# Tile 0's sparse heads: the gates go into the turning products, the branches add in PSUM, ScalarE copies the result

**Profile.** How to read it: one execution, slowest core, us unless ns; L and a number is a source line. 1 busy time by engine, 2 the same in 40 slices (tenths; PEclk the granted TensorE clock), 3 DMA queues, 4 the chain that set the end, 5 groups by cost and what they waited for, 6 DMA issues and landing times. The chain is left out here.

```text
span 2196.1 us, 17150 instructions
## 1 busy us (share of the span) xinstructions
PE 1508.8 (69%) x5298; PEld 870.1 (40%) x5298; DVE 1455.5 (66%) x3168; ACT 327.8 (15%) x782; POOL 987.3 (45%) x1058
## 2 busy tenths in 40 slices
PE   8988600377656448875772887656657656899998
PEld 7446600233225235432541553244433222476453
DVE  1246799888687865789788478877878676344101
ACT  1220100011111110111211011111320000123111
POOL 0001477677655555676455567753455453000000
PEclk9989855699876679996765999867668777999999
DMA  7335999999999999999999999999989999774672
GB/s 267 77 124 201 400 407 410 403 409 408 380 403 396 405 405 376 407 410 398 404 400 404 402 393 408 392 400 389 367 323 402 400 398 400 286 275 154 231 266 97
DMA packets 268532, 761.67 MB, mean 347 GB/s; under 512 B 21310, under 2 KB 46605, under 8 KB 267802
## 3 DMA queue, kind: packets, MB, share of 16 engines
q0 software_dynamic: 147456, 536.94, 62.3%
q1 hardware_dynamic: 120986, 223.64, 28.5%
HBM read 757.88 MB, written 2.62 MB: 346 GB/s over the span
## 5 line engine op out<-in xcount | busy, mean ns | idle before, releaser
L945 POOL DMA_INDIRECT ROWS<-in_peer_u,IDX x512 | 483.0, 943 | 436.5 <-DVE ROWS L990 285.9
L990 DVE SCALAR_TENSOR_TENSOR ROWS<-ROWS,XP 128x1024 f32<-128x1024 f32 x512 | 607.6, 1218 | 49.9 <-DMA ROWS<-in_peer_u,IDX 42.4
L945 POOL DMA_INDIRECT ROWS<-in_peer_v,IDX x512 | 490.4, 958 | 310.5 <-DVE XP L994 113.2
L994 DVE SCALAR_TENSOR_TENSOR XP<-ROWS,GATE,XP 128x1024 f32<-128x1024 f32 x316 | 406.2, 1285 | 196.4 <-DMA ROWS<-in_peer_v,IDX 192.2
L291 PE MATMUL bank<-ROWS,DG 128*128 128x512 f32 x774 | 367.5, 631 | 94.0 <-DMA ROWS<-in_peer_v,IDX 88.4
L291 PE MATMUL bank<-ring,XT 128*128 128x512 f32 (+6 forms) x912 | 389.9, 585 | 58.7 <-DMA ring<-in_ffn_w_up 30.6
L291 PEld LDWEIGHTS bank<-ring,XT 128*128 128x128 f32 x912 | 183.8, 213 | 245.3 <-issue 175.5
L291 PEld LDWEIGHTS bank<-ROWS,DG 128*128 128x128 f32 x774 | 152.9, 203 | 301.4 <-issue 174.9
L291 PE MATMUL bank<-XT,ring 128*128 128x128 f32 (+2 forms) x1504 | 202.6, 300 | 38.1 <-DMA ring<-in_w_in 19.6
L291 PEld LDWEIGHTS bank<-XT,ring 128*128 128x128 f32 (+1 forms) x1504 | 194.6, 204 | 50.6 <-DMA ring<-in_w_in 20.6
L390 POOL TENSOR_TENSOR stat<-stat,CN 128x1 f32<-128x1 f32 x5 | 2.7, 550 | 306.2 <-DVE stat L1870 132.4
(11 more groups left out here) (408 smaller groups left out, 1504.1 us busy)
## 6 DMA issues: line engine op xcount, KB each, us to landing
ring<-in_peer_w_q SPq DMA_DIRECT2D x16, 2048.0 KB, 19.0
ring<-in_ple_w_gate SPq DMA_DIRECT2D x9, 2048.0 KB, 19.1
ring<-in_ffn_w_gate SPq DMA_DIRECT2D x8, 2048.0 KB, 22.2
ring<-in_ffn_w_up SPq DMA_DIRECT2D x7, 2048.0 KB, 19.5
ring<-in_a_w_in SPq DMA_DIRECT2D x6, 2048.0 KB, 10.3
ring<-in_w_in SPq DMA_DIRECT2D x6, 2048.0 KB, 26.2
ring<-in_ffn_w_down SPq DMA_DIRECT2D x6, 2048.0 KB, 30.1
ROWS<-in_peer_u,IDX POOLq DMA_INDIRECT x512, 12.8
```

Of the source, the lines that this page charges most:

```text
L945: G.indirect_dma_start(ROWBUF[slot(n, c)][:, :], None, tables[table], bass.IndirectOffsetOnAxis(IDX[:, tt, c:c + 1], axis=0)).then_inc(row ...
L990: V.scalar_tensor_tensor(row, row, 1.0, XP[:, :], ALU.mult, ALU.mult, accum_out=ACTV[:, tt, c:c + 1]).then_inc(row_used, 1)
L994: V.scalar_tensor_tensor(XP[:, :], row, gate, XP[:, :], ALU.mult, ALU.add).then_inc(row_used, 1)
```

**Old kernel.**

| what | value |
| --- | --- |
| time, median of 3 | 2199.07 us (2198.22 to 2199.23) |
| the profiled execution | 2197.84 us, its span 2196.1 us |
| TensorE busy | 1508.8 us (69%) |
| VectorE busy | 1455.5 us (66%) |
| ScalarE busy | 327.8 us (15%) |
| DMA, mean over the span | 347 GB/s |
| granted TensorE clock, mean | 0.818 |

**Task.**

```python
    def block_fn(c):
        ...
        p_c = masked_softmax(s_c, dist_c >= 0)
        o_c = jnp.einsum('bhgqn,bnhd->bqhgd', p_c.astype(vc.dtype), vc)
        ...
        o_s = jnp.einsum('bhgqk,bhqnkd->bqhgd', p_s.astype(v_sel.dtype), v_sel)
        ...
        p_w = masked_softmax(s_w, mask_w)
        o_w = jnp.einsum('bhgqk,bkhd->bqhgd', p_w.astype(vwc.dtype), vwc)
        return gc[..., 0:1] * o_c + gc[..., 1:2] * o_s + gc[..., 2:3] * o_w
```

**Change tried.** It acts on tile 0 alone (`early`). VectorE's gate over the sum of a head moves ahead of the maximum of the next head; ScalarE spreads each of its three columns onto a diagonal (`GD`). TensorE multiplies the probabilities with these diagonals in place of transposing them, so that they come out turned and weighted; the three branches are then added in one PSUM group, and ScalarE copies the sum to `Y`. VectorE's scaling (`MIXO`) and its sum over branches go, and with them its last round of two rows (nine rounds in place of ten). Before the turns of each head TensorE makes one product of the identity with 512 columns of constants.

```diff
-            MIXO = [sb(f"MIXO{i}", [P, 3, HD], F32, st) for i in range(2)]
+            early = tt == 0
+            if early:
+                GD = [[sb(f"GD{i}{k}", [P, P], F32, st) for k in range(3)] for i in range(2)]
+            else:
+                MIXO = [sb(f"MIXO{i}", [P, 3, HD], F32, st) for i in range(2)]
...
             @block.tensor
...
                         h = i - 1
+                        if early:
+                            keep_warm_in_bank(f"warm{h}", 1)
+                            pe.wait_ge(*nth("gate_diag", 3 * h + 3))
                         pe.wait_ge(*nth("probs_ready", h + 1))
...
+                        if early:
+                            mul(b[:, 0:P], p[:, 0:P], GD[h % 2][1][:, :], True, True)
+                            mul(b[0:nc, T:T + P], p[:, 2 * n:2 * n + nc], GD[h % 2][0][:, :], True, True).then_inc(bank_ready(f"ts{h}"), 1)
+                        else:
...
+                        if early:
+                            last = mul(b[:, 0:P], p[:, n:n + P], GD[h % 2][2][:, :], True, True)
+                        else:
...
+                        if early:
+                            mul(o(0), PTS[h % 2][:, 0, :], VS[:, 0, 0, v], True, False)
+                            mul(o(0), PTS[h % 2][:, 1, :], VS[:, 1, 0, v], False, False)
+                            mul(o(0), PTC[h % 2][:, :], VCMP[0:nc, g, :], False, True).then_inc(bank_ready(f"o{h}"), 1)
+                            continue
...
             @block.scalar
-                for i in range(NH + 1):
+                for i in range(NH + 2 if early else NH + 1):
+                    if early and 1 <= i <= NH:
+                        h = i - 1
+                        A.wait_ge(*nth("gate_factor", h + 1))
+                        for k in range(3):
+                            A.activation(GD[h % 2][k][:, :], ident, ACT.Copy, scale=FC[:, h, k:k + 1]).then_inc(*tick("gate_diag"))
...
+                    if early and i >= 2:
+                        h = i - 2
+                        A.wait_ge(bank_ready(f"o{h}"), turn(f"o{h}"))
+                        copy(A, Y[:, tt, h * HD:(h + 1) * HD], result(f"o{h}")[:, 0:HD]).then_inc(bank_free(f"o{h}"), 1)
...
             @block.vector
-                for i in range(NH + 2):
+                def gate_factor(h):
+
+                    V.wait_ge(*nth("probs_ready", h + 1))
+                    V.reciprocal(FC[:, h, :], SM[:, h, :]).then_inc(*tick("dve_step"))
+                    V.wait_ge(*now("dve_step"))
+                    V.tensor_tensor(FC[:, h, :], FC[:, h, :], NG[:, h, :], ALU.mult).then_inc(*tick("gate_factor" if early else "dve_step"))
+
+                for i in range(NH + 1 if early else NH + 2):
                     gather_some(2)
+                    if early and i >= 1:
+                        gate_factor(i - 1)
...
+                    if early:
+                        continue
```

More of the change, by code:

```diff
@@ L2450, in _ @@
                             PE.wait_ge(bank_free(f"ts{h}"), turn(f"ts{h}") - 1)
-                        for j in range(tt + 1):
-                            tr(b[:, j * P:(j + 1) * P], p[:, j * P:(j + 1) * P], ident)
-                        tr(b[0:nc, T:T + P], p[:, 2 * n:2 * n + nc], ident).then_inc(bank_ready(f"ts{h}"), 1)
+                        if early:
+                            mul(b[:, 0:P], p[:, 0:P], GD[h % 2][1][:, :], True, True)
+                            mul(b[0:nc, T:T + P], p[:, 2 * n:2 * n + nc], GD[h % 2][0][:, :], True, True).then_inc(bank_ready(f"ts{h}"), 1)
+                        else:
+                            for j in range(tt + 1):
+                                tr(b[:, j * P:(j + 1) * P], p[:, j * P:(j + 1) * P], ident)
+                            tr(b[0:nc, T:T + P], p[:, 2 * n:2 * n + nc], ident).then_inc(bank_ready(f"ts{h}"), 1)
                         b = job(f"tw{h}")
@@ L2456, in _ @@
                             PE.wait_ge(bank_free(f"tw{h}"), turn(f"tw{h}") - 1)
-                        for j in range(tt + 1):
-                            last = tr(b[:, j * P:(j + 1) * P], p[:, n + j * P:n + (j + 1) * P], ident)
+                        if early:
+                            last = mul(b[:, 0:P], p[:, n:n + P], GD[h % 2][2][:, :], True, True)
+                        else:
+                            for j in range(tt + 1):
+                                last = tr(b[:, j * P:(j + 1) * P], p[:, n + j * P:n + (j + 1) * P], ident)
                         last.then_inc(bank_ready(f"tw{h}"), 1)
@@ L2489, in _ @@
                             ins.then_inc(*tick("probs_ready" if x == 2 else "act_step"))
-                    if i >= 1:
+                    if 1 <= i <= NH:
                         h = i - 1
@@ L2499, in _ @@
                             take_window(A, h)
+                    if early and i >= 2:
+                        h = i - 2
+                        A.wait_ge(bank_ready(f"o{h}"), turn(f"o{h}"))
+                        copy(A, Y[:, tt, h * HD:(h + 1) * HD], result(f"o{h}")[:, 0:HD]).then_inc(bank_free(f"o{h}"), 1)
                     act_last_input(i)
+                if early:
+                    for h in range(NH):
+                        A.wait_ge(bank_free(f"o{h}"), turn(f"o{h}"))
             @block.vector
             def _(dve):
-                for i in range(NH + 2):
+                def gate_factor(h):
[4 more added lines that the diff above has]
+                for i in range(NH + 1 if early else NH + 2):
                     gather_some(2)
+                    if early and i >= 1:
+                        gate_factor(i - 1)
                     if i < NH:
@@ L2529, in _ @@
                             take_window(V, h)
[L2530 to L2533, removed]
+                        gate_factor(h)
                         V.wait_ge(*now("dve_step"))
```

**Forecast.** It took VectorE to set the pace in the heads and full DMA later. The phase ending about 4.4 us sooner, less 2.3 us for two rows left over, nets about 2 us: 2197.5 us, range 2193.5 to 2206.

**After the run.** Slower: a run takes 1.3% more time than it did.

The changed kernel takes 2226.01 us (median of 8 runs, 2215.37 to 2232.13), against 2197.66 us for the kernel before beside it: a ratio of 1.0133, 95% interval 1.0113 to 1.0152. It is slower by 28 us.

What follows compares the result with a forecast made beforehand.

Steps and rivals of the forecast that it cites:

- end 4.4 us sooner: End of tile 0's heads: 5.4 us of VectorE work removed, an estimated 3 us wait added, two heads' rounds one shorter.
- VectorE sets the pace in the heads: Tile 0's heads: VectorE busy 11.37 of 12 us, DMA only 265 GB/s; rows freed sooner bring the full-DMA stretch forward.
- 0.68 us a head: VectorE's scaling and sum over branches in tile 0's heads, removed by the change: 5.4 us over eight heads.
- I expect the denser stream to lift the clock after two or three heads.: TensorE in tile 0's heads: granted clock rises from 0.50, at a cost of about 1 us.
- The case of a clock that stays low: Heads: clock stays 0.50, TensorE sets the round, heads grow some 10 us, to 2209 us; slower by over 0.2%: chance 0.2.
- The new round would be 6 us at the low clock: TensorE's round per head at 0.50: 3.77 us packed work, plus true products for turns and a constant product, about 1.6.
- A round of about 3.1 us at the full clock: TensorE's round per head in tile 0 at full clock, against 3.46 us for VectorE.
- VectorE's wait at the end of the heads: End of the phase: VectorE waits an estimated 3 us for the last head's diagonals, turns, products and copy.
- The two rows left over for later: Expert rows after the heads, 18 done there in place of 20: 1.14 us of VectorE each, 2.3 us.
- The rival: Heads: the new order of waits, not TensorE's in-order work at 0.50, sets the 7.26 us round; no chance given.

**Why the prediction was wrong.**

The forecast was 2197.5 us, at most 2206; the changed kernel took 2226. The main cause of the 28 us: the change adds TensorE work to a stretch in which TensorE, at a granted clock of 0.50, had no room, and so TensorE took over the round of a head. It was 4.14 us with VectorE setting it and became 7.26 us with TensorE packed; the heads grew by 22.4 us (39.21 to 61.65), where the prediction had them end 4.4 us sooner; 2.4 of the 22.4 come from a later first turning, nearly all the rest from the longer rounds. Taking out the constant product alone brought the kernel from 2226.0 to 2211.5 us, taking out the products with diagonals as well (plain transpositions, the gates left out) to 2203.7, and putting back the two expert rows that the change moves out of the heads to 2197.8, level with before. Each of these steps is known to some 4 us, as the ratios' intervals are near 0.2% either way; the traces, where the heads shrink by 15.2 and then 6.3 us and the stretch from the output projection's first sum to the last expert row by 3.0, agree there. Elsewhere single profiled executions differ by microseconds where no edit acts: the heads began between 1563.3 and 1569.1 us, and what follows the gather took 327.9 us without the constant product and 318.9 to 321.7 in all other kernels.

- **VectorE sets the pace in the heads, so each row freed sooner there brings the later, full stretch forward.** True of the kernel before, but it gave little room to gain: VectorE's round was 4.14 us and TensorE's packed work 3.77, so at the clock of 0.50 TensorE allowed at most 0.37 us a head, whatever VectorE was spared. The prediction had both numbers and still booked 0.68 us a head, counting on a higher clock. With TensorE's extra work removed the rounds averaged 4.04 us.
- **"I expect the denser stream to lift the clock after two or three heads."** This is the step that failed. The clock stayed at 0.50 through all the heads of the changed kernel, with TensorE's records filling 11.39 of 12 us, and the round there was 7.26 us. The case of a clock that stays low was named as the way to a slower kernel, and it is what happened.
- **"The new round would be 6 us at the low clock": 7.26.** The constant product was taken as 1.6 us and takes 2.37, of which 0.30 is TensorE's wait for the product's own end (the helper frees the bank only then). Three products with diagonals take 1.81 us where three transpositions took 0.70, so 1.11 more; the forecast 6 less 3.77 and 1.6 leaves 0.6 for that. Both terms were too small: 3.77, 2.37 and 1.11 are 7.25. So even the slow case, 2209 us, was 17 us too low.
- **A round of about 3.1 us at the full clock: 4.17.** With a run-up of constant products ahead of the heads the first heads ran at 1.00, and their rounds were still 4.17 us, next to the 4.14 of the kernel before at 0.50. So the low clock makes the loss (7.26 against 4.17 us), but the full one would have brought no gain: the added work eats up all that it gives.
- **VectorE's wait at the end of the heads, an estimated 3 us: 10.64**, since TensorE was far behind it; 5.77 with TensorE's extra work removed.
- **The two rows left over for later, 2.3 us of VectorE: 3.7 to 4.1.** In all five kernels with the two rows displaced, the stretch from the first sum of the output projection to the last expert row is 260.4 to 260.8 us; before it is 256.75, and with the rows put back 257.64. The rows go to where the DMA is already full: two blocks of 128x1024 float32 are 1.05 MB, by estimate 2.6 us at the 399 GB/s that the DMA moved from 1700 to 1875 us, next to the 3.0 us that putting them back gave. What makes up the rest isn't settled.

The rival, that the new chain of waits (VectorE's factors, ScalarE's diagonals, TensorE, ScalarE's copy) sets the round, is mostly out: TensorE shows no gap in 16 us without the constant product, and ScalarE's diagonals lie ready before they are wanted. It is left with the 2.4 us at the first head, and with 0.47 us in every second round of the variant with neither addition, where TensorE does wait for the diagonals.

What stays open is why the granted clock rises in some of these streams and not in others. The variant with plain transpositions and the constant product reached 1.00 by 1600 us, with the last heads still to do, the changed kernel never did, and with the run-up the 1.00 was lost within the heads, after a stretch in which TensorE's records filled 9.39 of 10 us. The median with the run-up is below its profiled execution (2205.05 against 2211.01 us); whether the clock held longer in the others isn't known.

**What to carry to other kernels.**

Before work is moved off the engine that sets the pace, read the next engine's packed time per round from start to start: the gain is capped by the gap between the two (here 0.37 us a head), and work added to the second engine beyond that gap is paid in full, in every round in which that engine does not wait anyway. Price added TensorE work at the clock that the stretch has, not at one hoped for, and count the wait of a helper product for its own end. An engine's share of idle time over the whole kernel (TensorE was busy for 69% of it) says nothing about the room in the stretch (11.46 of 12 us there).

**What the runs showed of the hardware that was not expected.**

A TensorE that looks full need not be one at full clock. Without the constant product TensorE's records fill 16.00 of 16.00 us, at a granted 0.50; the stream of 512-column products of the output projection, in the changed kernel, started at 0.50 at 1633.61 us and was at 1.00 from 1640 us on:

```profile
1632.00:1636.00 4.00, 3.27 (x8) 1.65 (x7) 3.40 (x6) 1.19 (x2) 2.84 (x4) 0.50 0.49 140
1636.00:1640.00 4.00, 4.00 (x6) 1.54 (x5) 0.00 (x0) 0.00 (x0) 0.91 (x1) 0.56 0.92 312
1640.00:1644.00 4.00, 4.00 (x11) 1.78 (x10) 0.30 (x1) 0.00 (x0) 0.00 (x0) 1.00 0.18 72
```

The Trainium skill's page "TensorE: Matmul & The Clock Gate", section "Why this matters for your kernels", advises to keep TensorE busy continuously for full throughput; the output projection agrees with that, the heads do not, and there the measurement decides.

At 0.50, three float32 products of probabilities with a diagonal take 1.81 us where three transpositions of the same tiles take 0.70. The Trainium skill's page "TensorE: Matmul & The Clock Gate", section "Terms", says that the transposition mode is 4 times faster for float32; here it is 2.6 times over these three, one of which has only 7 columns of weights.
